# Weights of a hybrid decoder block stored tile by tile in DRAM

## What was changed

Every weight but w_ada is stored in DRAM in the order in which it is loaded: one block per load, within it one row per partition that holds all that this partition receives. The rows of DRAM that one load reads per partition go from 16 pieces of 1 KB to one of 16 KB (wv), from 16 of 512 B to one of 8 KB (winu, wgu), from 8 of 4 KB to one of 32 KB (wglu), from 16 of 2 KB to one of 32 KB (wo) and from 4 of 2 KB to one of 8 KB (wd). The number of loads, their bytes, destinations, issue order and waits stay as they are. The host does the reordering ahead of the launch.

```diff
-    d.w_in = din("w_in", [D, 5120])
+    d.w_in = din("w_in", [16, 128, 16, 256]); d.w_u = din("w_u", [8, 128, 16, 128])
-    d.w_glu = din("w_glu", [1024, 1024])
-    d.w_out = din("w_out", [D, D]); d.w_gu = din("w_gu", [D, 2 * DFF]); d.w_dn = din("w_dn", [DFF, D])
+    d.w_glu = din("w_glu", [128, 8, 1024])
+    d.w_out = din("w_out", [4, 128, 16, 512]); d.w_gu = din("w_gu", [88, 128, 16, 128]); d.w_dn = din("w_dn", [44, 128, 4, 512])
...
-        e.dma_start(out=t.wv[i % 3][:], in_=w_in[:, :, j * 1024 + h * 256:j * 1024 + (h + 1) * 256]).then_inc(s.d_wv[i % 3], 16)
+        e.dma_start(out=t.wv[i % 3][:], in_=d.w_in[i]).then_inc(s.d_wv[i % 3], 16)
...
-        e.dma_start(out=t.winu[cc % 2][:], in_=w_in[:, :, 4096 + cc * 128:4096 + (cc + 1) * 128]).then_inc(s.d_winu[cc % 2], 16)
+        e.dma_start(out=t.winu[cc % 2][:], in_=d.w_u[cc]).then_inc(s.d_winu[cc % 2], 16)
...
-    e.dma_start(out=t.wglu[:], in_=d.w_glu.rearrange("(kc p) c -> p kc c", p=128)).then_inc(s.d_wglu, 16)
+    e.dma_start(out=t.wglu[:], in_=d.w_glu[:]).then_inc(s.d_wglu, 16)
-        e.dma_start(out=t.wo[cg % 2][:], in_=w_out[:, :, cg * 512:(cg + 1) * 512]).then_inc(s.d_wo[cg % 2], 16)
+        e.dma_start(out=t.wo[cg % 2][:], in_=d.w_out[cg]).then_inc(s.d_wo[cg % 2], 16)
...
-                e.dma_start(out=t.wgu[i % 4][:], in_=w_gu[:, :, j * DFF + f * 128:j * DFF + (f + 1) * 128]).then_inc(s.d_wgu[i % 4], 16)
+                e.dma_start(out=t.wgu[i % 4][:], in_=d.w_gu[i]).then_inc(s.d_wgu[i % 4], 16)
...
-            e.dma_start(out=t.wd[m % 4][:], in_=d.w_dn[part * 512:(part + 1) * 512, cg * 512:(cg + 1) * 512].rearrange("(f p) c -> p f c", p=128)).then_inc(s.d_wd[m % 4], 16)
+            e.dma_start(out=t.wd[m % 4][:], in_=d.w_dn[m]).then_inc(s.d_wd[m % 4], 16)
```

More of the change, by code:

```diff
@@ L53, in declare @@
     d.n1w = din("n1w", [128, 16]); d.n2w = din("n2w", [128, 16]); d.fnw = din("fnw", [1, D])
-    d.w_in = din("w_in", [D, 5120]); d.rnw = din("rnw", [128, 8])
+    d.w_in = din("w_in", [16, 128, 16, 256]); d.w_u = din("w_u", [8, 128, 16, 128]); d.rnw = din("rnw", [128, 8])
     d.A_re = din("A_re", [128, 32]); d.A_im = din("A_im", [128, 32]); d.LS = din("LS", [128, 32])
@@ L58, in declare @@
     d.Dq = din("Dq", [128, 8])
-    d.w_glu = din("w_glu", [1024, 1024]); d.bglu = din("bglu", [128, 8])
-    d.w_out = din("w_out", [D, D]); d.w_gu = din("w_gu", [D, 2 * DFF]); d.w_dn = din("w_dn", [DFF, D])
+    d.w_glu = din("w_glu", [128, 8, 1024]); d.bglu = din("bglu", [128, 8])
+    d.w_out = din("w_out", [4, 128, 16, 512]); d.w_gu = din("w_gu", [88, 128, 16, 128]); d.w_dn = din("w_dn", [44, 128, 4, 512])
     d.ident = din("ident", [128, 128]); d.maskT = din("maskT", [128, 512]); d.qdec = din("qdec", [128, 512])
@@ L288, in pool_program @@
     join(e, s.end1)
-    w_in = d.w_in.rearrange("(kc p) c -> p kc c", p=128)
     def load(h, j):
@@ L341, in pool_program @@
     join(e, s.end3)
-    e.dma_start(out=t.wglu[:], in_=d.w_glu.rearrange("(kc p) c -> p kc c", p=128)).then_inc(s.d_wglu, 16)
-    w_out = d.w_out.rearrange("(kc p) c -> p kc c", p=128)
+    e.dma_start(out=t.wglu[:], in_=d.w_glu[:]).then_inc(s.d_wglu, 16)
     for cg in range(4):
@@ L346, in pool_program @@
             e.wait_ge(s.pe_wo, 8 * (cg - 1))
-        e.dma_start(out=t.wo[cg % 2][:], in_=w_out[:, :, cg * 512:(cg + 1) * 512]).then_inc(s.d_wo[cg % 2], 16)
+        e.dma_start(out=t.wo[cg % 2][:], in_=d.w_out[cg]).then_inc(s.d_wo[cg % 2], 16)
     join(e, s.end_n2)
-    w_gu = d.w_gu.rearrange("(kc p) c -> p kc c", p=128)
     for part in range(11):
@@ L1211, in pairC, with tile @@
         return np.ascontiguousarray(cm.reshape(32, 2, 16, 64).transpose(1, 3, 0, 2).reshape(128, 512))
+    def tile(w, *order):
+        return np.ascontiguousarray(w.transpose(*order))
     common = dict(
         w_ada=g("w_ada")[0], b_ada=g("b_ada")[0][None, :], n1w=pl(g("norm1_w")[0], 16), n2w=pl(g("norm2_w")[0], 16),
-        fnw=g("final_norm_w")[None, :], w_in=g("w_in")[0], rnw=pl(g("ret_norm_w")[0], 8),
+        fnw=g("final_norm_w")[None, :], w_in=tile(g("w_in")[0][:, :4096].reshape(16, 128, 4, 4, 256), 3, 2, 1, 0, 4).reshape(16, 128, 16, 256),
+        w_u=tile(g("w_in")[0][:, 4096:].reshape(16, 128, 8, 128), 2, 1, 0, 3), rnw=pl(g("ret_norm_w")[0], 8),
         A_re=A_re, A_im=A_im, LS=LS, B_re=pairB(g("s5_b_re")[0]), B_im=pairB(g("s5_b_im")[0]),
         C_re=pairC(g("s5_c_re")[0]), C_im=pairC(g("s5_c_im")[0]), Dq=pl(g("s5_d")[0].reshape(-1), 8),
-        w_glu=g("w_glu")[0], bglu=pl(g("b_glu")[0], 8), w_out=g("w_out")[0], w_gu=g("w_gate_up")[0], w_dn=g("w_down")[0],
+        w_glu=tile(g("w_glu")[0].reshape(8, 128, 1024), 1, 0, 2), bglu=pl(g("b_glu")[0], 8),
+        w_out=tile(g("w_out")[0].reshape(16, 128, 4, 512), 2, 1, 0, 3),
+        w_gu=tile(g("w_gate_up")[0].reshape(16, 128, 2, 44, 128), 3, 2, 1, 0, 4).reshape(88, 128, 16, 128),
+        w_dn=tile(g("w_down")[0].reshape(11, 4, 128, 4, 512), 0, 3, 2, 1, 4).reshape(44, 128, 4, 512),
         ident=ident, maskT=maskT.reshape(128, 512), qdec=qdec.reshape(128, 512), kdec=kdec,
```

## The program it belongs to

```python
mod = (silu(c) @ w_ada + b_ada)                       # 2048 -> 6*2048
sh1, sc1, g1, sh2, sc2, g2 = split(mod, 6)
h = rms_norm(x, norm1_w) * (1 + sc1) + sh1
q, k, v, g, u = split(h @ w_in, [1024, 2048, 3072, 4096])   # 2048 -> 5120
ret = head_group_norm(retention(rotary(q), rotary(k), v))   # 4 heads of 256
ret_out = silu(g) * ret
ssm_g = gelu(s5_scan(u, ...))
ssm_out = ssm_g * sigmoid(ssm_g @ w_glu + b_glu)      # 1024 -> 1024
x = x + g1 * (concat([ret_out, ssm_out]) @ w_out)     # 2048 -> 2048
h = rms_norm(x, norm2_w) * (1 + sc2) + sh2
gate, up = split(h @ w_gate_up, 2)                    # 2048 -> 2*5632
x = x + g2 * ((silu(gate) * up) @ w_down)             # 5632 -> 2048
return rms_norm(x, final_norm_w)
```

## Baseline

| | |
|---|---|
| median of 3 runs | 3226.4 us |
| profiled execution | 3224.58 us, span 3223.5 us on the slowest core |
| spans of the cores | 3197.3 to 3223.5 us |
| TensorE matmul busy | 2266.3 us (70%) |
| VectorE, ScalarE, GpSimd busy | 1044.8, 419.3, 408.9 us |
| mean granted clock of the slowest core | 0.769 |
| DMA packets | 287308 with 197.98 MB written; 203584 under 512 B |
| chain that ended last | PE 64%, DMA 14%, DVE 12%, issue 5% |

### One profiled run, no edit

How to read it: one execution, slowest core, us unless ns; L and a number is a source line. 1 busy time by engine, 2 the same in 40 slices (tenths; PEclk the granted TensorE clock), 3 DMA queues, 4 the chain that set the end, 5 groups by cost and what they waited for, 6 DMA issues and landing times.

```text
span 3223.5 us, 29023 instructions; the slowest of 8 cores (3197.3 to 3223.5 us)
## 1 busy us (share of the span) xinstructions
PE 2266.3 (70%) x10520; PEld 1064.4 (33%) x10520; DVE 1044.8 (32%) x1644; ACT 419.3 (13%) x740; POOL 408.9 (13%) x486
## 2 busy tenths in 40 slices
PE   3343467575757590798985675888889889988893
PEld 0011225252525240333332232333333333433341
DVE  1111111212121107766663233034323442244225
ACT  0132201111111210111110103200000000000002
POOL 1011111212111100122221000200111011100100
PEclk7566578787878695555555887898999889988996
DMA  8988852112211230000003530834774467536742
GB/s 142 209 176 180 165 101 27 26 27 27 27 27 27 20 33 18 1 1 1 1 1 85 98 53 0 93 34 57 79 79 43 44 71 79 62 30 66 79 53 118
DMA packets 287308, 197.98 MB, mean 61 GB/s; under 512 B 203584, under 2 KB 267584, under 8 KB 282176
## 3 DMA queue, kind: packets, MB, share of 16 engines
q0 software_dynamic: 277664, 151.04, 37.4%
q1 hardware_dynamic: 9504, 45.07, 4.1%
HBM read 338.73 MB, written 8.39 MB: 108 GB/s over the span
## 4 chain that ended last, share of the span: by engine, by line
PE 64%; DMA 14%; DVE 12%; issue 5%; ACT 4%; POOL 1%; DVEq 0%; SPq 0%; ACTq 0%; POOLq 0%
PE psum L647 19%; PE psum L657 12%; DMA wada<-w_ada 7%; PE psum L551 7%; PE psum L473 5%; PE psum L459 5%; PE psum L618 4%; PE psum L525 4%; DVE wd L1137 3%; DMA wv<-w_in 3%; PE psum_y L587 2%; PE psum_y L562 1%; DMA wglu_sb<-w_glu 1%; DVE state L904 1%; DVE wo L1110 1%
## 5 line engine op out<-in xcount | busy, mean ns | idle before, releaser
L647 PE MATMUL psum<-h2T,wgu 128*128 128x512 bf16 x2816 | 611.2, 380 | 9.5 <-DMA wgu<-w_gu 9.5
L657 PE MATMUL psum<-wd,act 128*128 128x512 bf16 x1408 | 394.2, 450 | 147.0 <-DVE wd L1137 147.0
L647 PEld LDWEIGHTS psum<-h2T,wgu 128*128 128x128 bf16 x2816 | 275.8, 98 | 343.0 <-issue 11.9
L1143 DVE TENSOR_TENSOR xres<-psum,xres 128x512 f32<-128x512 f32 x352 | 243.3, 692 | 200.7 <-PE psum L657 171.7
L657 PEld LDWEIGHTS psum<-wd,act 128*128 128x128 bf16 x1408 | 154.8, 112 | 386.4 <-issue 278.5
L1131 DVE TENSOR_TENSOR act<-psum,sgb 128x512 bf16<-128x512 f32 x88 | 60.9, 692 | 569.3 <-PE psum L647 569.3
L356 POOL DMA_DIRECT2D wgu<-w_gu x88 | 100.7, 1151 | 1079.1 <-PE psum L647 952.0
L459 PE MATMUL psum<-h1T,wv 128*128 128x512 bf16 x768 | 173.6, 390 | 83.6 <-DMA wv<-w_in 83.6
L473 PE MATMUL psum<-wv,h1T 128*128 128x256 bf16 x1536 | 176.4, 280 | 72.4 <-DMA wv<-w_in 72.4
L806 ACT ACTIVATE sgb<-psum 128x512 bf16<-128x512 f32 x88 | 52.5, 597 | 1038.5 <-PE psum L647 1038.5
L473 PEld LDWEIGHTS psum<-wv,h1T 128*128 128x128 bf16 x1536 | 154.2, 101 | 94.5 <-issue 73.2
(11 more groups left out here) (216 smaller groups left out, 2087.2 us busy)
## 6 DMA issues: line engine op xcount, KB each, us to landing
wada<-w_ada POOLq DMA_DIRECT2D x96, 512.0 KB, 10.0
wgu<-w_gu POOLq DMA_DIRECT2D x88, 512.0 KB, 11.3
wd<-w_dn POOLq DMA_DIRECT2D x44, 512.0 KB, 18.0
wv<-w_in POOLq DMA_DIRECT2D x16, 1024.0 KB, 13.2
xs<-xp SPq DMA_DIRECT2D x8, 1024.0 KB, 12.2
xs<-xm SPq DMA_DIRECT2D x8, 1024.0 KB, 17.0
xres<-xm SPq DMA_DIRECT2D x8, 1024.0 KB, 21.5
wo<-w_out POOLq DMA_DIRECT2D x4, 2048.0 KB, 32.8
```

The costliest lines, as they stand in the source:

```text
L647: ins = e.matmul(t.p[i % 6][:], t.wgu[(2 * f + j) % 4][:, kc, :], t.h2T[:, kc, g * 512:(g + 1) * 512], start=(kc == 0), stop=(kc == 15))
L657: ins = e.matmul(t.p[i % 6][:], t.act[part % 2][:, fi, tt * 128:(tt + 1) * 128], t.wd[m % 4][:, fi, :], start=(fi == 0), stop=(fi == 3))
L1143: e.tensor_tensor(t.xres[:, tt, c], t.p[(part * 48 + 16 + cg * 8 + tt) % 6][:], t.xres[:, tt, c], op=ALU.add).then_inc(s.xd, 1)
```

## A guess before measuring

The prediction took only weight loads TensorE waits for to count, near 140 us, mostly bytes. Gains of 18, 4, 2 each for first winu and wgu, and 12 us make 38 us; less 3 us for the clock: 3191 us, between 3168 and 3212.

## On the chip

New time over old: 0.9893, so faster.

The changed kernel takes 3192.5 us (median of 6 runs) against 3225.6 us for the kernel before, measured beside it: ratio 0.9893, 95% interval 0.9862 to 0.9925.

A forecast was written before the change was run, and what follows sets the result against it.

The forecast's parts named there:

- The sum: All loads TensorE waits for: gains of wv, first winu and wgu, and wglu together, 38 us, before 3 us taken back.
- The term for wglu: wglu load, 40.7 us, mostly contention with xres: if turns go by packet, larger packets overtake xres, 0 to 24, say 12 us.
- The forecast's upper end, 24 us: wglu load: the most its larger packets might gain by overtaking xres, in a range from 0 us.
- The term for wv: Eight wv loads, each about 5 us bytes, 4 us packets and latency: 128 packets instead of 2048 save 2.3 us each, 18 us.
- The first wv: Head 0's wv load, 18.7 us, competes with tables: larger packets win a greater share, 4 us, besides 2.3 us off each wv.
- The step taken for the first winu and wgu together: First winu and wgu loads, waits of 8.7 and 9.5 us: a gain of 2 us each.
- The feed-forward gained nothing, as forecast: Feed-forward stage: loads run ahead and 147.0 us of waits end with VectorE's multiply, so fewer packets buy nothing.
- The 3 us set aside for TensorE's clock: TensorE's granted clock, 7 to 8 tenths in retention, may fall a little when it idles less: 3 us taken back.
- The forecast's strongest way to a slower kernel: Retention stages: clock 0.70 instead of 0.80 lengthens 350 us by 50 us, giving 3238 us; slower had chance 0.03.

## Looking back

### Why the prediction was right, and which terms were mis-sized

**The time and its sign held, in part by luck.** 3191 us was forecast, within 3168 to 3212, and 3192.5 us was measured, ratio 0.9893 (0.9862 to 0.9925). The sum agrees better than its terms do: wglu gained 5.8 us more than forecast, the wv loads 7.5 us and the first winu and wgu 1.7 us less.

**The main cause is the single load of w_glu.** With only w_glu stored in rows of 32 KB per partition the kernel took 0.9940 (0.9919 to 0.9960) of its former time, over half of the gain; with only w_in stored anew it took 0.9957 (0.9942 to 0.9971), which is the rest. TensorE stands idle for wglu, which shares the 16 DMA engines with 8 MB of xres (the residual's input) from another queue. Stored anew it landed in 22.9 us instead of 40.7. When xres was held back until wglu had landed, the old layout needed 17.9 us and the new one 16.8. So about 1 us was the load's own, and the other 17 us were turns on the engines. While wglu was moving, its 1024 old packets let some 873 of xres pass, and its 128 new ones some 141. The other queue pays: the median xres took 30.8 us instead of 21.5 with only w_glu changed, and 53.9 in the whole change, where wo's rows are long too. The Trainium skill, "DMA: Bandwidth & Descriptors", section "Queues, rings and completion order", says that each DMA engine goes round robin between its queues packet by packet, with several descriptors to a packet; the trace agrees in the turns, though its own packets, one per row here, are counted otherwise: about one of 8 KB passed for one of 32 KB.

**The term for wglu was too small.** The prediction took 12 us as the middle of 0 to 24, unsure whether turns go by packet; it is 17.8 us. The trace before could have told: the 873 packets of xres for 1024 of wglu, though twice their size (8 KB against 4), are turns by packet and not by bytes. From there the sum comes out. By the 3.0 us per 1 MB read that the shortest wgu and wv loads show, 141 packets of 8 KB are 3.3 us; wglu's first packet starts 4.9 us after its issue beside xres and 2.5 us without; with the 16.8 us that makes an estimate of 22.5 us, and 22.9 were measured. The same working gives 41 us for the old layout, measured 40.7. The forecast's upper end, 24 us, would be wglu as if xres weren't there.

**The term for wv was too large.** The prediction took 4 us of the 9 us load as packets and latency, and gave 2.3 us of it to packets, a split that no row of the trace gave. The seven wv loads after the first fell by 1.0 us each. 0.6 us of that is GpSimd's issuing instruction, 0.54 us instead of 1.16: the load's first packet starts 1.30 us after the issue instead of 1.91 (medians over eight cores of the loads that open a pair, after the first head). So 1920 packets fewer shortened what comes after by 0.4 us only. The shortest landings for 512, 1024 and 2048 KB written (wgu, wv, wo) were 6.5, 9.0 and 13.8 us before and are 5.0, 8.0 and 12.2, with 1920 packets fewer in each, which saves 1.5, 1.0 and 1.6 us. So the same packets saved are worth different times, and not less in the larger load. A straight line through the first two after the change gives 2.0 us fixed, and one through the first and the third 2.6 us, so most of the 4 us is fixed and stays. The Trainium skill, "DMA: Bandwidth & Descriptors", section "Anatomy of one DMA — SWDGE (gpsimd) path", gives a fixed part of about 2.0 us that doesn't depend on the size; the 2.0 to 2.6 us of this case are near it.

**The first wv was seen rightly, and for the right reason.** It runs beside the tables that SyncE loads. 2.3 and 4 us were forecast, 7.5 us were measured, and the last table landed at 20.5 us instead of 14.0: the same exchange as at wglu, here 161 packets of GpSimd's queue for 168 of SyncE's. The table of 2 KB that stands ahead of the large ones is stored as 128 rows of 16 bytes, and it landed in 12.7 us instead of 4.3. No run held the tables back. The step taken for the first winu and wgu together, 4 us, measured 2.3 us.

**The feed-forward gained nothing, as forecast.** Its 132 loads hold most of the packets. With only their layout changed the DMA share of the stage fell from 0.57 to 0.34, and the kernel took 0.9986 (0.9956 to 1.0016) of its time; TensorE's 147 us of waiting for VectorE's multiply of wd stayed at 147.0 us. There the loads run ahead of TensorE, and VectorE ends its waits.

**Closeness in DRAM was not the cause.** The name of the change suggests contiguous blocks. With every block contiguous but in the old 287308 packets the kernel took 1.0024 (1.0007 to 1.0040) of its time, and wglu 41.0 us. The row that one packet carries is what matters, not the neighbourhood of the rows.

**The 3 us set aside for TensorE's clock were about right.** From 425 to 1050 us the granted clock was 0.81 on all eight cores before and 0.80 on seven of them after. The 1536 products of 128x256 with wv took 177.4 to 179.3 us per core after, against 175.9 to 176.9 before. Over all kernels they took 177.8 us in the mean where w_in was stored anew (24 cores) and 176.0 us where it wasn't (40 cores); the 768 of 128x512 took 174.7 and 174.1 us. That is some 2.4 us given back in retention, which leaves 32.2 of the 34.6 us that the loads gained, against 33.1 us between the medians. It came with shorter waits; that these cause it is argued and not shown. The forecast's strongest way to a slower kernel, a clock of 0.70 there, did not come.

**The profiled execution after is the longest of the five behind the ratio.** By the first product of the feed-forward the slowest core was 32.2 us ahead (at 2002.1 instead of 2034.3 us). From 2060 to 3100 us the granted clock was 0.92 before, and 0.91 or 0.92 on six of the eight cores after. The other two, at 0.90, were the slowest of their execution with 3207.6 and 3190.8 us, and the first of them took 1205.5 us from that product to its end where the core before took 1189.2. That execution took 3208.6 us and the four others 3182.8 to 3196.5 us, so this looks like spread between executions; the traces don't rule out a small price of the change.

What stays open is why 1920 packets fewer save 1.5, 1.0 and 1.6 us on loads of three sizes, and why the cores fall into two groups at wglu (40.7 to 40.9 and 35.6 to 37.5 us before). No run here varied the size of packets in steps.

### What to carry to other kernels

Look for the loads at whose end an engine stands idle, and change the layout of those; here one load of 161 gave over half of the gain and 132 gave none that could be measured. Where such a load runs beside another queue's, count the packets of both: about one is exchanged for one, so the load in fewer and larger packets finishes first. Holding back the load that isn't needed yet does as much as a new layout: wglu took 17.9 us instead of 40.7 in the old layout, and the kernel 3207.3 us in one execution, against 3209.8 us with w_glu stored anew. A fall in packets or in the DMA share by itself is no gain.

### What the runs showed of the hardware that was not expected

- Two queues on the same DMA engines exchanged about one packet for one, whatever its size: 128 packets of 32 KB (read) let 124 to 145 packets of 8 KB pass, and some 160 of wv, of 16 KB, let 168 pass that mostly carried 16 bytes.
- With 128 packets instead of 1024, wglu went from 40.7 to 22.6 us with nothing else changed, and the median xres from 21.5 to 30.8 us.
- 1920 packets fewer in a load of 1024 KB (written) shortened it by 1.0 us only, with 0.6 us of that in the issuing instruction.
- Blocks that are contiguous in DRAM but read in 1 KB pieces in an order by piece were slightly slower than the same pieces taken from the full matrix, 1.0024 (1.0007 to 1.0040), with the last five wv loads on the chain at 9.4 to 10.4 us against 9.0 to 9.5; the cause wasn't sought.
